# The first unit's choice cut in two: a short one over eight by eight candidates ahead, the full choice of sixteen behind the second query block's split

## What was changed

`vector_first_eight` is new: the best eight of each 128 scores, 8 x 8 sums, the best eight of these, and their indices, with its own increment of `indexed`. It takes the place of the full choice in s = 0. The best eight of the sixteen-by-sixteen sums lie in the first eight by eight, so rows 0 to 7 are the same. The full choice of unit 0 moves to s = 1, behind the split of block 3, and writes only indices 8 to 15. POOL waits for the second increment ahead of row 8; units from 1 on wait for one increment more.

```diff
             if s == 0:
                 self.vector_split(st.first + 1, (0,))
-                for part in self.CHOICE:
-                    self.vector_choose(0, part)
+                self.vector_first_eight()
             else:
                 if s == 1:
                     dve.wait_ge(self.lo_made, PARTS * (st.first + s + SLOTS))
                 self.vector_split(st.first + s + SLOTS)
+            if s == 1:
+                for part in self.CHOICE:
+                    self.vector_choose(0, part)
...
-        dve.scalar_tensor_tensor(self.index[:, u, :], self.half_index[:, 0, :], float(KEYS), self.half_index[:, 1, :], ALU.mult,
+        k = slice(TOPK // 2 if u == 0 else 0, TOPK)
+        dve.scalar_tensor_tensor(self.index[:, u, k], self.half_index[:, 0, k], float(KEYS), self.half_index[:, 1, k], ALU.mult,
                                  ALU.add).then_inc(self.indexed, 1)
-        dve.wait_ge(self.indexed, u + 1)
+        dve.wait_ge(self.indexed, u + 2)
...
+    def vector_first_eight(self):
+
+        dve, step, n = self.dve, self.v_step, TOPK // 2
+        square, k = [P, n, n], slice(0, n)
...
+        for j in range(2):
+            dve.wait_ge(self.scored, j + 1)
+            values = self.scores[:, 0, j * KEYS:(j + 1) * KEYS]
+            then(dve.max(self.best[:, j, k], values))
+            then(dve.max_index(self.best_at[:, j, k], self.best[:, j, k], values))
+        step.of(dve.tensor_copy(self.best_atf[:, :, k], self.best_at[:, :, k]))
+        sums, top = self.pick_from[:, 0:n * n], self.cand[:, 0, k]
+        then(dve.tensor_tensor(sums.rearrange("p (a b) -> p a b", a=n), self.best[:, 0, k, None].to_broadcast(square),
+                               self.best[:, 1, None, k].to_broadcast(square), ALU.add))
+        then(dve.max(top, sums))
+        then(dve.max_index(self.cand_at[:, k], top, sums))
+        step.of(dve.tensor_scalar(self.part[:, 0, k], self.cand_at[:, k], 3, None, ALU.logical_shift_right))
+        then(dve.tensor_scalar(self.part[:, 1, k], self.cand_at[:, k], n - 1, None, ALU.bitwise_and))
+        then(dve.tensor_copy(self.partf[:, :, k], self.part[:, :, k]))
+        for j in range(2):
+            hot = self.hot[:, j, k, k]
+            then(dve.tensor_tensor(hot, self.C["iota"][:, None, k].to_broadcast(square), self.partf[:, j, k, None].to_broadcast(square),
+                                   ALU.is_equal))
+            then(dve.tensor_tensor(hot, hot, self.best_atf[:, j, None, k].to_broadcast(square), ALU.mult))
+        then(dve.tensor_reduce(self.half_index[:, :, k], self.hot[:, :, k, k], AX, ALU.add))
+        dve.scalar_tensor_tensor(self.index[:, 0, k], self.half_index[:, 0, k], float(KEYS), self.half_index[:, 1, k], ALU.mult,
+                                 ALU.add).then_inc(self.indexed, 1)
+        dve.wait_ge(self.indexed, 1)
...
-            pool.wait_ge(self.indexed, u + 1)
+            pool.wait_ge(self.indexed, u + 1 + int(u > 0))
             for k in range(TOPK - APART if u == UNITS - 1 else TOPK):
                 n = u * TOPK + k
+                if n == TOPK // 2:
+                    pool.wait_ge(self.indexed, 2)
```

More of the change, by code:

```diff
@@ L2699, in vector_choose, with then @@
         dve.tensor_scalar(self.soft[:, u, 0:1], self.cand[:, u, 0:1], -1.0, None, ALU.mult).then_inc(self.neg_top, 1)
+    def vector_first_eight(self):
+        dve, step, n = self.dve, self.v_step, TOPK // 2
+        square, k = [P, n, n], slice(0, n)
+        def then(ins):
+            step.of(ins)
+            dve.wait_ge(step.sem, step.n)
+        for j in range(2):
[21 more added lines that the diff above has]
+        dve.wait_ge(self.indexed, 1)
```

## The program it belongs to

```python
qh = (xb @ wq).reshape(PEER_BLOCK, H_P, 2, D_QP // 2)
s1 = jnp.einsum('thd,hnd->thn', qh[:, :, 0], sub_keys[0])      # 128 scores per token and head
s2 = jnp.einsum('thd,hnd->thn', qh[:, :, 1], sub_keys[1])      # 128 more
v1, i1 = lax.top_k(s1, TOPK)                                   # TOPK = 16
v2, i2 = lax.top_k(s2, TOPK)
cand = (v1[..., :, None] + v2[..., None, :]).reshape(PEER_BLOCK, H_P, TOPK * TOPK)
sc, ci = lax.top_k(cand, TOPK)
idx = take(i1, ci // TOPK) * N_KEYS + take(i2, ci % TOPK)      # which 16 experts
gate_w = jax.nn.softmax(sc, axis=-1)
act = gelu(einsum('thkd,td->thk', expert_u[idx], xb))
out = einsum('thk,thkd->td', gate_w * act, expert_v[idx])
```

## Baseline

| | us |
|---|---|
| median of 3 runs | 1849.99 |
| lowest, highest | 1842.43, 1850.44 |
| the profiled execution's own time | 1842.17 |
| its span | 1840.9 |
| PE busy | 1695.7 (92%) |
| DVE busy | 1188.2 (65%) |
| ACT busy | 752.1 (41%) |
| POOL busy | 396.1 (22%) |
| data moved by POOL's queue | 268.45 MB |

### Profiler output for the unedited kernel

The page is one execution under the profiler, slowest core; times in us unless marked ns, Lnnn a source line. Parts: engine busy times, 40 slices in busy tenths (PEclk is TensorE's granted clock), DMA queues, the critical chain, the costliest instruction groups (busy, mean ns, idle before and its releaser), DMA issues.

```text
span 1840.9 us, 23146 instructions
## 1 busy us (share of the span) xinstructions
PE 1695.7 (92%) x9262; PEld 1289.1 (70%) x9262; DVE 1188.2 (65%) x2130; ACT 752.1 (41%) x1323; POOL 396.1 (22%) x340
## 2 busy tenths in 40 slices
PE   8999999999999999999999999987788788878888
PEld 7979988977799888989999988863333333333333
DVE  5776654765566547864362666789777766677755
ACT  4655534444355436774363754442212221121211
POOL 0220000000000000002011000435545544545551
PEclk9999999999999999999999999999989878988899
DMA  6336555544455553532231225799999999999997
GB/s 254 137 115 218 186 183 183 176 168 160 160 179 188 183 183 138 175 126 73 90 117 67 93 92 184 289 385 422 422 421 421 422 421 422 422 422 421 421 422 302
DMA packets 62955, 453.85 MB, mean 247 GB/s; under 512 B 7000, under 2 KB 7128, under 8 KB 8448
## 3 DMA queue, kind: packets, MB, share of 16 engines
q0 software_dynamic: 37152, 268.45, 35.2%
q1 hardware_dynamic: 25040, 178.27, 27.1%
q10 hardware_dynamic: 656, 5.66, 0.9%
HBM read 451.15 MB, written 1.05 MB: 246 GB/s over the span
## 4 chain that ended last, share of the span: by engine, by line
PE 70%; DMA 15%; DVE 7%; ACT 4%; POOL 2%; issue 1%; DVEq 0%; ACTq 0%; POOLq 0%
PE banks L624 16%; PE banks L626 16%; PE banks L625 16%; DMA uv_rows<-expert_uv,index 15%; PE banks L2529 11%; DVE uv_rows L2715 3%; POOL uv_rows L2745 2%; PE banks L1969 1%; PE banks L1958 1%; ACT weights_hi L601 1%; DVE weights_lo L610 1%; PE banks L2303 1%; PE banks L1951 1%; ACT diag L2594 1%; DMA weights<-weights 0%
## 5 line engine op out<-in xcount | busy, mean ns | idle before, releaser
L2529 PE MATMUL banks<-uv_rows,diag 128*128 128x512 f32 x1024 | 504.4, 655 | 115.5 <-ACT diag L2594 115.5
L610 DVE TENSOR_TENSOR weights_lo<-weights,weights_hi 128x1024 fp32r<-128x1024 f32 x325 | 397.2, 1263 | 250.7 <-ACT weights_hi L601 250.7
L2529 PEld LDWEIGHTS banks<-uv_rows,diag 128*128 128x128 f32 x1024 | 212.6, 211 | 406.0 <-issue 269.6
L601 ACT ACTIVATE weights_hi<-weights 128x1024 fp32r<-128x1024 f32 x328 | 328.9, 1052 | 356.4 <-PE banks L626 339.6
L624 PE MATMUL banks<-x_hi,weights_hi 128*128 128x256 f32 (+1 forms) x1472 | 424.1, 288 | 5.1 <-DVE weights_lo L610 1.6
L626 PE MATMUL banks<-x_hi,weights_lo 128*128 128x256 f32 (+1 forms) x1472 | 417.6, 284 | 0.0
L625 PE MATMUL banks<-x_lo,weights_hi 128*128 128x256 f32 (+1 forms) x1472 | 417.3, 283 | 0.0
L2715 DVE CUSTOM_DVE_ANT_0 uv_rows<-uv_rows,tokens 128x1024 f32<-128x1024 f32 x256 | 305.6, 1223 | 147.4 <-DMA uv_rows<-expert_uv,index 147.4
L2745 POOL DMA_INDIRECT uv_rows<-expert_uv,index x254 | 312.9, 1232 | 311.5 <-PE banks L2529 261.9
L624 PEld LDWEIGHTS banks<-x_hi,weights_hi 128*128 128x128 f32 x1472 | 278.6, 189 | 12.3 <-DVE weights_lo L610 3.2
L626 PEld LDWEIGHTS banks<-x_hi,weights_lo 128*128 128x128 f32 x1472 | 278.8, 189 | 0.0
(11 more groups left out here) (382 smaller groups left out, 2074.0 us busy)
## 6 DMA issues: line engine op xcount, KB each, us to landing
weights<-weights SPq DMA_DIRECT2D x164, 1024.0 KB, 4.8
uv_rows<-weights SPq DMA_DIRECT2D x4, 1024.0 KB, 7.7
uv_rows<-expert_uv,index POOLq DMA_INDIRECT x254, 17.5
sb_first<-constants_first ACTq DMA_DIRECT2D x1, 1920.0 KB, 8.6
sb_always<-constants_always ACTq DMA_DIRECT2D x1, 1627.5 KB, 8.7
sb_peer<-constants_peer ACTq DMA_DIRECT2D x1, 1544.0 KB, 7.5
h<-x SPq DMA_DIRECT2D x1, 1024.0 KB, 5.9
out<-h SPq DMA_DIRECT2D x4, 256.0 KB, 4.6
```

The lines of the kernel that those rows point to most:

```text
L601: self.act.activation(self.w_hi[b % SLOTS][:, f], raw[:, f], ACT.Copy).then_inc(self.hi_made, 1)
L610: self.dve.tensor_tensor(self.w_lo[b % SLOTS][:, f], self.landing(b)[0][:, f], self.w_hi[b % SLOTS][:, f], ALU.subtract).then_inc(self.lo_ ...
L2529: mm = pe.matmul(self.bank(2 * t + half), self.diag[:, k, :], self.uv[ROW_BUFFER[n]][:, f], start=(u < NT and k == 0), stop=(u >= UNITS - ...
```

## A guess before measuring

The gathers' DMA stream was taken to bound the kernel from 1240 us on; -2.9 us at the first gap and +5.5 us ahead of rows 8 to 10 gave +2.6 us, 1852.6 us on the median of 1849.99, range 1841 to 1860.

## Measured

The edit hardly moved the run time (+0.21%).

The changed kernel takes 1852.36 us in the median of 20 runs (1846.12 to 1856.73), the kernel before 1848.24 us in 20 runs beside it (1842.09 to 1851.11). The ratio is 1.0021, with a 95% interval of 1.0012 to 1.0030: 3.9 us more (2.2 to 5.5). The forecast was 1852.6 us and +2.6 us. The direction and the place were right and the size too small. That the absolute number fits so closely is partly luck: the median of before, taken over more runs, came out 1.75 us lower than the one on which the forecast stood.

A forecast was written before the change was run, and what follows sets the result against it.

The forecast's parts named there:

- What bounds the kernel: From 1240 us to the end the gathers' DMA stream, without gaps, at 421 to 423 GB/s.
- The first gap: 2.9 us in the DMA stream before the first gather's data; forecast to close, then be given back at rows 9 and 10.
- The short choice: On DVE ahead of row 0: index ends at 1176.4, or 1177.6 with durations of 256 columns; row 0 3.4 us earlier.
- the second cast: DVE's second cast in the short choice: held by POOL's splitting, so that it ends at about 1174.85.
- The stop of PE: Ahead of block 4's product, waiting for DVE's low part behind the full choice: 2.65 us late, shifting everything up to row 20.
- no second stop: PE at later query blocks: DVE catches up, with 1.4 us to spare at block 5, so no further wait.
- The clock: Rival: PE's clock falls to 1.2 GHz in the new stop, adding 1.7 to 3.5 us; 15%.
- No loss, the late signal: Rival: PE's semaphores run later than its rows, as at block 3, so the 2.65 us shrink to 1 or nothing; 16%.
- The sum: DMA stream: -2.9 us in front, +5.5 us ahead of rows 8 to 10, net +2.6 us; PE's chain +2.65.

The follow-up runs named there:

- the split on DVE: Changed kernel with full choice cut in two, tokens moved, and POOL's split of block 2 given to DVE: ratio 1.0013 to the kernel before; with the GELU first, 0.9997.
- the GELU first: Kernel before with ACT's GELU and diagonals of rows 4 to 7 moved right behind the copy of block 7's queries: ratio 0.9997 to the kernel before.
- the stop filled: Changed kernel with 19 extra unread matmuls on PE around block 2's scores, where it would wait: ratio 1.0012 to the kernel before.
- the full choice alone: Kernel before with unit 0's full choice moved behind block 3's split, without the short choice: ratio 1.0042 to the kernel before.

## Afterwards

### Why the prediction was right, and where it was too small

**What bounds the kernel.** Right. The stream is full (421 to 422 GB/s) behind its last gap in all nine profiles, which is the one at row 20, or an earlier one where that is closed; holding row 0 back by 3.4 us did not move the end, and moving row 20 did, until the stream took over.

**The first gap is closed and given back.** Right in the trace (gaps at 1204 to 1208 and 1210 to 1214) and by the held row 0. Row 10 went out at 1212.37 and row 20 at 1238.74, each 1.8 to 1.9 us later than forecast, for the reasons that follow.

**The short choice.** Its upper bound, 1177.6, was wrong: the index ended at 1178.55. I had POOL hold the second cast; it held the bit operation before that, and the first product after it, a kind for which I allowed nothing. The Trainium skill, page "SBUF — State Buffer", section "Who interferes with whom", also has this case: an instruction of DVE with two SBUF inputs contends with a GpSimd instruction that reads SBUF. The trace agrees, and the split on DVE shows it: 2.30 us against 0.23. I read from that page only what fitted the one long row that I had. For the front it costs nothing. But block 3's split began at 1178.92 instead of 1178.47 (1.07 us behind ACT's first piece, which began at 1177.40), and this 0.45 us went through the full choice into PE's stop.

**The stop of PE.** Right in place, and the low part of block 4 ended it as forecast, though the larger of the two waits was the one for the copy. Forecast 2.65 us of delay, measured 3.1. The difference is the 0.45 us just named. That there is no second stop was right: the next scores came every 6.6 us.

**The clock.** The failing step. It was counted as nothing in the forecast, as a rival at 15% with +1.7 to +3.5 us; and a clock under 1.00 between 1190 and 1210 was one of the signs named for being wrong. It came, with 1.5 us: after waits of 1.70 and 1.11 us the granted clock was 0.75 over 5 us of a PE busy throughout, and filling these waits took away 1.4 us of the stage. The trace before held a wait of 2.73 us with a clock of 0.66 behind it. It is not alone there: of the 28 waits of PE of over 2.2 us behind the first gather, 27 have a clock of 0.50 to 0.71 over the next 5 us, and one (3.24 us, ahead of 1311.74) has 1.00. So the likeliest case should have had it. A short wait by itself need not bring it, as the single 1.11 us with the split on DVE shows. The Trainium skill, page "TensorE: Matmul & The Clock Gate", section "Loop structure matters more than you think", speaks for back-to-back matmuls for just this reason, with a long wait between every two as its bad case. The trace agrees, and two waits of under 2 us each were enough here.

**No loss, the late signal.** In the kernel before, block 3's queries were copied only 1.9 us after PE's rows had gone on. That did not shrink the stop: PE's delay was at least the 2.65 us that its rows gave.

**The sum.** 2.65 + 0.45 + 1.5 = 4.6 us at row 20 (measured 4.64), 4.5 at the end. The ratio of the times (2.2 to 5.5 us) holds both this and the forecast's 2.6; that the forecast was too small is shown by the profiles, not by it.

### What to carry to other kernels

Ask of a transfer started earlier which later transfer of the same stream waits for something else; what is gained in front is given back there. When a piece of work is moved on an engine, look at what is queued behind its new place, and price the stop of another engine with its clock: here 3.1 us of stop cost 4.6. Cutting the moved piece in two (3.4 and 6.4 us instead of 9.8), with the tokens moved to make room, took most of the loss away.

### What was not expected of the hardware

A bit operation on 128x8 elements took 2.21 us and a product of 128x64 2.30 us beside POOL's split of 128x1024; with POOL idle 0.17 and 0.23.

In five of the nine profiles ACT's copy of one block's queries was released by something that the profile calls "remote", 1.9 to 3 us after PE's rows had gone on: at block 3 in the kernel before, with row 0 held and with the GELU first, at block 2 in both kernels with the split on DVE. In these it came 10.3 to 10.9 us after row 0 was issued. In the changed kernel, with the stop filled and with the full choice alone it is not there; with the full choice in two parts block 3's copy comes 1.7 us after PE's rows too, under another name. Two comparisons point at the start of the gathers. Holding row 0 by 3.4 us, and nothing else, brings the late copy at block 3 (2.8 us after PE's rows; 0.1 in the changed kernel), and with row 0 6 us earlier than before it moves from block 3 to block 2. Against it, with the full choice alone block 4's copy, 10.0 us after row 0, was not late. No run takes the gathers away, so the cause stays open.
